# A hybrid decoder step on one core: the prompt's attention scores taken as two rounded products over 128 partitions

**Trace summary.** How to read it: one execution, slowest core, us unless ns; L and a number is a source line. 1 busy time by engine, 2 the same in 40 slices (tenths; PEclk the granted TensorE clock), 3 DMA queues, 4 the chain that set the end, 5 groups by cost and what they waited for, 6 DMA issues and landing times. The chain is left out here.

```text
span 4612.4 us, 68660 instructions
## 1 busy us (share of the span) xinstructions
PE 4024.9 (87%) x20727; PEld 2571.3 (56%) x20729; DVE 2216.7 (48%) x4207; ACT 1575.5 (34%) x3208; POOL 1160.0 (25%) x979
## 2 busy tenths in 40 slices
PE   6999998999979988967886487999999999999970
PEld 4444444555546665644443365667666666676650
DVE  1601984565545554535555423543444433434438
ACT  1001113454445444433432123443433433333420
POOL 0100000000013333320000374444444444444330
PEclk7999995896889999988887798999999999999985
DMA  3001321110029999991111426997888887786966
GB/s 102 19 22 60 104 66 55 37 38 1 10 91 403 396 390 400 378 357 64 64 59 52 132 92 189 260 280 199 223 223 224 239 206 182 184 212 159 284 134 207
DMA packets 352798, 784.16 MB, mean 170 GB/s; under 512 B 30696, under 2 KB 210280, under 8 KB 317286
## 3 DMA queue, kind: packets, MB, share of 16 engines
q0 software_dynamic: 118304, 470.93, 33.8%
q1 hardware_dynamic: 234318, 310.93, 20.4%
HBM read 642.81 MB, written 139.32 MB: 170 GB/s over the span
## 5 line engine op out<-in xcount | busy, mean ns | idle before, releaser
L1549 POOL DMA_INDIRECT y_s<-y_rows,scatter_now x322 | 542.5, 1685 | 414.8 <-DVE scatter_now L1718 247.7
L1608 PE MATMUL y_ps<-down_w,hiddenT 128*128 (+1 forms) x1416 | 642.4, 597 | 1.4 <-DVE y_rows L1719 1.4
L1617 PE MATMUL gate_up_ps<-gu_high,x_highT 128*128 128x512 f32 x1416 | 573.3, 405 | 31.2 <-DVE x_lowT L1700 21.0
L200 PE MATMUL p_bank<-xT,wcol 128*128 128x512 f32 (+1 forms) x1600 | 592.6, 530 | 5.1 <-DMA wcol<-in_w_in_dram 3.3
L1619 PE MATMUL gate_up_ps<-gu_high,x_lowT 128*128 128x512 f32 x1416 | 557.1, 393 | 0.0
L1618 PE MATMUL gate_up_ps<-gu_low,x_highT 128*128 128x512 f32 x1416 | 555.6, 392 | 0.0
L200 PEld LDWEIGHTS p_bank<-xT,wcol 128*128 128x128 f32 x1600 | 278.4, 191 | 301.7 <-issue 300.3
L1608 PEld LDWEIGHTS y_ps<-down_w,hiddenT 128*128 128x128 f32 x1416 | 256.3, 191 | 260.4 <-issue 259.6
L559 PE MATMUL scores<-k_head,q_head 64*128 64x512 f32 (+3 forms) x640 | 350.1, 683 | 24.3 <-DMA v_head<-out_dram 20.8
L1706 DVE TENSOR_TENSOR gu_low<-gu_raw,gu_high 128x1024 fp32r<-128x1024 f32 x260 | 301.1, 1220 | 115.2 <-ACT gu_high L1656 112.9
L1541 POOL DMA_INDIRECT x_rows<-x_s,gather_now x179 | 180.3, 1007 | 590.6 <-DVE gather_now L1694 511.5
(11 more groups left out here) (251 smaller groups left out, 5411.4 us busy)
## 6 DMA issues: line engine op xcount, KB each, us to landing
gu_raw<-in_w_gate_dram SPq DMA_DIRECT2D x64, 1024.0 KB, 11.9
gu_raw<-in_w_up_dram SPq DMA_DIRECT2D x64, 1024.0 KB, 15.6
down_w<-in_w_down_dram SPq DMA_DIRECT2D x64, 1024.0 KB, 6.7
wcol<-in_w_in_dram SPq DMA_DIRECT2D x20, 512.0 KB, 4.0
x_s<-x SPq DMA_DIRECT2D x17, 512.0 KB, 2.6
xin<-in_x_prompt_dram SPq DMA_DIRECT2D x16, 512.0 KB, 3.6
out_dram<-rows POOLq DMA_DIRECT2D x8, 1024.0 KB, 8.3
x_res<-in_x_prompt_dram SPq DMA_DIRECT2D x16, 512.0 KB, 4.4
```

Source lines behind the costliest of these rows:

```text
L200: mm = nc.tensor.matmul(bank[c][:, 0:n], wcol[u][:, k, :], xT[:, k, s:s + n], start=(k == 0), stop=(k == KT - 1))
L1549: pool.indirect_dma_start(out=g.y[half], out_offset=bass.IndirectOffsetOnAxis(ap=to[half][:], axis=0), in_=y[half][:], in_offset=None, com ...
L1608: mm = nc.tensor.matmul(y_ps[half][:], hT[:, k, :], down[:, w(half, k)], start=(k == 0), stop=(k == F // P - 1))
L1617: nc.tensor.matmul(out, x_high[:, k, :], both(gu_high, k), start=(k == 0), stop=False)
```

**Old kernel.**

| | us |
|---|---|
| median of three executions | 4586.09 |
| the profiled execution, its own time | 4614.3 |
| span of the trace | 4612.4 |
| granted TensorE clock, mean of the span | 0.906 of full |
| from 80 us to 684 us: products of the input projection | 604 |
| from 684 us to 704.5 us: no product | 20.5 |
| from 704.5 us to 1337.3 us: prompt attention | 632.8 |

**Computes.**

```python
p = x @ w_in                                  # q, k, v: 4 heads of 128; two halves of 512 for the conv module
def attn_map(qh, kh):                         # 64 columns of a head
    s = (qh @ kh.T) * 64 ** -0.5
    return softmax(where(causal, s, -1e30))
a = attn_map(q[..., :64], k[..., :64]) - lam * attn_map(q[..., 64:], k[..., 64:])
o = a @ v                                     # for every head, 2048 queries
```

**Change tried.** Each score product in float32 over 64 partitions is replaced by two products of type fp32r over 128 partitions. For a map, the stationary operand holds the rounded part of q in one half of the partitions and the rest of q in the other half. The moving operand is the rounded part of k, the same in both halves, in the first product, and the rest of k, the same in both halves, in the second. So all four part products are in the sum.

The parts are made in `in_projection`: ACT writes the rounded part of a chunk (one more copy, into the buffer `gate`, which the convolution module no longer needs then), POOL subtracts it from the feature in two halves of 1024 (into the two `xin` buffers) and stores all. `prompt_attention` loads twelve pieces of 64 partitions by 2048 for each head with POOL's queue in place of two loads on SP's. The buffers for the probabilities of map 1 are two in place of three.

```diff
@@ in_projection, ACT, keep_features
+                        if first < VF and s < SEQ:
+                            if c == 0:
+                                wait(act, parts_out, (2 * i + (u + first - QF)) * 48)
+                            nc.scalar.copy(feat_high[:, s:s + n].bitcast(F32R), bank[c][:, 0:n]).then_inc(high_ready, 1)
                         nc.scalar.copy(feat[u][:, s:s + n], bank[c][:, 0:n]).then_inc(feat_ready, 1)
@@ ACT, before the q features
+            act.wait_ge(glu_ready, H)
@@ POOL
-            def store_feature(i, first, to):
+            def store_feature(i, first, to, high, low):
                 for u in range(2):
+                    n, h = 2 * i + first + u - QF, 2 * i + u
                     pool.wait_ge(feat_ready, (2 * i + first + u + 1) * NCH)
-                    pool.dma_start(to[2 * i + u], feat[u][:]).then_inc(feat_stored[u], 16)
+                    pool.dma_start(to[h], feat[u][:]).then_inc(feat_stored[u], 16)
+                    pool.wait_ge(high_ready, 4 * (n + 1))
+                    pool.dma_start(high[h], feat_high.bitcast(F32R)).then_inc(parts_out, 16)
+                    for half in range(2):
+                        at = slice(half * D, (half + 1) * D)
+                        nc.gpsimd.tensor_tensor(feat_low[half].bitcast(F32R), feat[u][:, at], feat_high[:, at],
+                                                ALU.subtract).then_inc(low_ready, 1)
+                        pool.wait_ge(low_ready, 2 * n + half + 1)
+                        pool.dma_start(low[h, :, at], feat_low[half].bitcast(F32R)).then_inc(parts_out, 16)
+                    pool.wait_ge(parts_out, 48 * (n + 1))
@@ prompt_attention, loads
-                sp.dma_start(q[u][:], g.qT[h, :, 0:SEQ]).then_inc(head_in[u], 16)
-                sp.dma_start(k[u][:], g.kT[h, :, 0:SEQ]).then_inc(head_in[u], 16)
+        @block.gpsimd
+        def _(pool):
+            for h in range(H):
+                u = h % 2
+                if h >= 2:
+                    pool.wait_ge(pv_done, (h - 1) * GH + TURNS)
+                for m in range(2):
+                    of, top, low = (slice(a, a + HD) for a in (m * HD, 0, HD))
+                    pool.dma_start(q[u][m][top, :], g.q_high[h, of, :]).then_inc(parts_in[u], 16)
+                    pool.dma_start(q[u][m][low, :], g.q_low[h, of, :]).then_inc(parts_in[u], 16)
+                    for half in (top, low):
+                        pool.dma_start(k_high[u][m][half, :], g.k_high[h, of, :]).then_inc(parts_in[u], 16)
+                        pool.dma_start(k_low[u][m][half, :], g.k_low[h, of, :]).then_inc(parts_in[u], 16)
@@ PE
-                                mm = nc.tensor.matmul(b[:, 0:w], q[u][m * HD:(m + 1) * HD, qi * P:(qi + 1) * P],
-                                                      k[u][m * HD:(m + 1) * HD, c * 512:c * 512 + w],
-                                                      start=True, stop=not last)
+                                for first, k in ((True, k_high), (False, k_low)):
+                                    mm = nc.tensor.matmul(b[:, 0:w], q[u][m][:, qi * P:(qi + 1) * P],
+                                                          k[u][m][:, c * 512:c * 512 + w], start=first,
+                                                          stop=not (first or last))
```

More of the change, by code:

```diff
@@ L125, in in_projection @@
             "last_kept", "last_out", "conv_step", "conv_out", "feat_stored0", "feat_stored1", "rows_ps",
-            "rows_ready", "rows_out0", "rows_out1", "tail_out")
+            "rows_ready", "rows_out0", "rows_out1", "tail_out", "high_ready", "low_ready", "parts_out")
         x_in, w_arrived = (x_in0, x_in1), (w_in0, w_in1)
@@ L132, in in_projection @@
         QF, KF, VF = 2 * H, 3 * H, 4 * H
+        feat_high, feat_low = gate[:, 0:SEQ], [xin[half][:] for half in range(2)]
         sample = lambda i, a, b: units[i][:, PAST + SEQ:].rearrange("p (b r) -> p b r", r=EXT)[:, :, a:b]
@@ L393, in store_rows @@
                     pool.dma_start(to_sample[:, h:h + P], rows[u][0:TAIL, QT, :]).then_inc(rows_out[u], 16)
-            store_feature(0, QF, g.qT)
-            store_feature(1, QF, g.qT)
+            pool.wait_ge(tail_out, 16)
+            store_feature(0, QF, g.qT, g.q_high, g.q_low)
+            store_feature(1, QF, g.qT, g.q_high, g.q_low)
             pool.wait_ge(last_kept, 2)
@@ L402, in _ @@
             store_conv(0)
-            store_feature(0, KF, g.kT)
+            store_feature(0, KF, g.kT, g.k_high, g.k_low)
             store_rows(0, 0, g.k_prompt, g.k_sample)
             store_conv(1)
-            store_feature(1, KF, g.kT)
+            store_feature(1, KF, g.kT, g.k_high, g.k_low)
             store_rows(1, 0, g.k_prompt, g.k_sample)
@@ L413, in _ @@
             pool.wait_ge(conv_out, 16 * H)
+            pool.wait_ge(parts_out, 48 * 2 * H)
             for u in range(2):
@@ L458, in prompt_attention @@
         sb = lambda n, s, dt=F32: ctx.enter_context(nc.sbuf_tensor(n, s, dt))
-        q = [sb(f"q_head{u}", [P, SEQ]) for u in range(2)]
-        k = [sb(f"k_head{u}", [P, SEQ]) for u in range(2)]
+        q = [[sb(f"q_parts{u}_{m}", [P, SEQ], F32R) for m in range(2)] for u in range(2)]
+        k_high = [[sb(f"k_high{u}_{m}", [P, SEQ], F32R) for m in range(2)] for u in range(2)]
+        k_low = [[sb(f"k_low{u}_{m}", [P, SEQ], F32R) for m in range(2)] for u in range(2)]
         v = [sb(f"v_head{u}", [P, QT, P]) for u in range(2)]
         out = [sb(f"o_head{u}", [P, QT, P]) for u in range(2)]
-        prob = [[sb(f"prob{m}_{b}", [P, SEQ]) for m in range(2)] for b in range(3)]
+        prob0 = [sb(f"prob0_{b}", [P, SEQ]) for b in range(3)]
+        prob1 = [sb(f"prob1_{b}", [P, SEQ]) for b in range(2)]
+        prob = lambda m, qi: prob1[qi % 2] if m else prob0[qi % 3]
         turned = [sb(f"mix_turned{b}", [P, 512]) for b in range(2)]
@@ L475, in prompt_attention @@
         (in0, in1, scores_ready, part_max, row_max, bias_ready, exp_done, summed, inverted, coef_ready, mixed, ps_turned,
-         sb_turned, pv_done, o_kept, out_free, out0, out1) = sems(
+         sb_turned, pv_done, o_kept, out_free, out0, out1, parts0, parts1) = sems(
             nc, ctx, "head_in0", "head_in1", "scores_ready", "part_max", "row_max", "bias_ready", "exp_done", "summed",
             "inverted", "coef_ready", "mixed", "ps_turned", "sb_turned", "pv_done", "o_kept", "out_free",
-            "out_stored0", "out_stored1")
-        head_in, stored = (in0, in1), (out0, out1)
+            "out_stored0", "out_stored1", "parts_in0", "parts_in1")
+        head_in, stored, parts_in = (in0, in1), (out0, out1), (parts0, parts1)
         NCH = [qi // 4 + 1 for qi in range(QT)]
@@ L489, in prompt_attention @@
         E_FREE = 1
+        HEAD_DMAS = 12 * 16
         cut = lambda qi: (NCH[qi] + 2) // 2
@@ L548, in _ @@
                 for u in range(2):
-                    pe.wait_ge(head_in[u], 48 * i + 48)
+                    pe.wait_ge(head_in[u], 16 * i + 16)
+                    pe.wait_ge(parts_in[u], HEAD_DMAS * i + HEAD_DMAS)
                     for what, qi, m in steps():
@@ L576, in _ @@
                                             turn[n % TURNS][:, t * P:(t + 1) * P],
-                                            prob[qi % 3][0][:, c * 512 + t * P:c * 512 + (t + 1) * P], g.ident[:])
+                                            prob(0, qi)[:, c * 512 + t * P:c * 512 + (t + 1) * P], g.ident[:])
                                     mm.then_inc(ps_turned, 1)
@@ L625, in _ @@
                             w = (qi + 1) * P
-                            nc.vector.scalar_tensor_tensor(out=prob[b][0][:, 0:w], in0=prob[b][1][:, 0:w],
-                                                           scalar=coef[:, b:b + 1], in1=prob[b][0][:, 0:w],
+                            nc.vector.scalar_tensor_tensor(out=prob(0, qi)[:, 0:w], in0=prob(1, qi)[:, 0:w],
+                                                           scalar=coef[:, b:b + 1], in1=prob(0, qi)[:, 0:w],
                                                            op0=ALU.mult, op1=ALU.add).then_inc(mixed, 1)
@@ L1871, in build @@
     g.kT = scratch("kT_s", [H, P, TP])
+    g.q_high, g.q_low, g.k_high, g.k_low = (scratch(n, [H, P, SEQ], F32R)
+                                            for n in ("q_high_s", "q_low_s", "k_high_s", "k_low_s"))
     g.convT = scratch("convT_s", [H, P, TP])
```

4 lines of the change are left out of this document (2 added, 2 removed).

**Estimate beforehand.** PE was taken to bound prompt attention, with DVE next; PE and the convolutions bound the projection's end. 4614.3 - 138 (attention) + 12 (load) + 30 (projection) = 4518 us, less half of 28 gives 4505; range 4450 to 4605.

**After the run.** The kernel now needs 2.6% less time.

The changed kernel took 4472.6 us (median of four, 4469.7 to 4474.9), the kernel before beside it 4591.7 us (median of four); the ratio is 0.974, 95% interval 0.972 to 0.976. In the profiled executions the span of the trace went from 4612.4 to 4472.2 us, 140 us less.

| | before | after | difference |
|---|---|---|---|
| last product of the projection ends | 683.7 | 707.7 | +24.0 |
| first load of attention issued | 693.1 | 721.3 | +28.2 |
| first score product | 704.5 | 758.0 | load: 11.4, now 36.7, +25.3 |
| last product of attention ends | 1337.3 | 1196.9 | attention: 632.8, now 438.9, -193.9 |
| from there to the end of the span | 3275.1 | 3275.3 | +0.2 |

What follows compares the result with a forecast made beforehand.

Steps and rivals of the forecast that it cites:

- The projection, 30 us: End of the projection: making and storing the parts delays the later of two chains by 30 us.
- Both chains: Projection's end: PE's products, 27 us later, and DVE's convolutions, the last ending at 702 us; POOL's queue couples them.
- the three features named: Projection: PE waits 4 us at K0 (k's first feature) and 10 us each at K2 and V0 (k's third, v's first).
- The load, 12 us: Load of head 0 before attention: 6.3 MB of parts and 1 MB of v take 23 us, 12 more.
- Attention, a gain of 138: Prompt attention falls from 633 to 495 us: four heads 474 at full clock, plus 21 for slow clock.
- the step that added stalls to DVE's sum: Attention: 92 us of DVE work plus 10 of stalls make 102 us for a head's 16 blocks at full clock.
- The walk: Attention: one block period followed engine by engine; 11.0 us for n = 16 after scaling, 7.5 for n = 12.
- The clock, 21 us for 60 at 1.2 GHz: Attention: the clock falls in each head for 15 us, 60 in all, costing 21 us.
- The price of a microsecond at 1.2 GHz: Attention: each microsecond at 1.2 GHz costs about 0.35 us, as PE's doubled work exceeds DVE's sum.
- Half of the 28 us: Whole kernel: the profiled execution was 28 us above the median; half is taken off, 4518 becoming 4504 us.
- DVE stalls nothing, 440 us: Rival, attention: the rates hold and DVE never stalls; attention 440 us, the whole 4450 us, chance 0.06.
- The clock never comes back: Rival, attention: the clock stays at 1.2 GHz within each head; four heads 720 us, the whole about 4730, chance 0.10.

Runs made afterwards that it cites:

- the run that has it alone: The changed kernel's projection, making and storing the parts, with the attention of the kernel before; ratio 1.006 to the kernel before, 4625.5 us.
- padded kernel: The kernel before, float32 products kept, each map's q in a 128-partition buffer with zeros in 64; ratio 0.973, 4474.7 us against 4601.9.
- upper-half kernel: The changed kernel with both score products over only the upper 64 partitions, the rest of q left out; ratio 0.985 to the kernel before, 4541.5 us.

**Why the prediction was right, and where it was off.**

I predicted 4505 us with a range of 4450 to 4605; 4472.6 was measured. For a profiled execution the sum was 4518, and the profiled one took 4474 (span 4472.2). Two misses of opposite sign stand in that: attention gained 56 us more than forecast, the load cost 13 more. By its steps:

- **The projection, 30 us** (bounds 10 and 50): 28.2 in the profile, 27.4 in the run that has it alone. Both chains came as drawn: the first convolution's store 11 us late (10), the last store at 706 (702), the last product at 707.7 (711). PE's way there was another than drawn: it stood 3.1, 6.4 and 5.5 us at the three features named, for which I had 4, 10 and 10, and the clock was at 1.2 GHz for 17 us around these gaps, which I had only as an "if". A subtract took 2.36 us and not 1.9; beside a convolution the first of each feature took as long, the second 3.67; four features cost DVE about 18 us where 15 stood (82.5 + 80.2 + 2.9 for a slower first tap, less twice 73.8). The Trainium skill, "SBUF — State Buffer", on its two separate sides, lets a DVE operation with two SBUF inputs and a GpSimd operation that reads SBUF exclude each other for a whole instruction, and this run agrees: beside the taps four of eight subtracts took some 1.3 us more, and each of the eight cost DVE about 2.2 us, nearly its own length.
- **The load, 12 us**: 25.3. I multiplied the bytes by the old rate, 319 GB/s, and they came at 221. The bound I named, half rate at 35 us more, had the direction right, but I put it on POOL's queue; two runs show that neither queue nor type matters, and the packets show that the shape does.
- **Attention, a gain of 138** (bounds 67 and 159): 194, outside my bounds. The size failed in the step that added stalls to DVE's sum, and in the clock. A head's 16 blocks were to take 92 + 10 us at full clock and took 91.4 (heads 1 and 3); four heads of 10.6 us less are 42 of the 56 us. The tail, set at 16.5, is 17.6 between heads. That PE would no longer be the bound was right (62 us off PE bring 4.3). The walk gave 11.0 for n = 16, where 10.72 is measured, but 7.5 for n = 12, where the blocks took 6.95: the 0.4 us of stall that I gave to most blocks are not there. The sum of DVE itself was high too, as it held spacings in which DVE still waited for PE: 0.685 for a maximum that takes 0.645 back to back, 2.7 us in a head.
- **The clock, 21 us for 60 at 1.2 GHz**: 38 us, all in the small blocks or at a head's end. They cost little there: the blocks of heads 0 and 2, with 10.7 and 13.7 us of it, took 1.3 and 4.3 us longer than those of heads 1 and 3, some 6 us in all where 21 stood, which is the rest of the 56. (The kernel before had 280 us at 1.2 GHz, not 262: I had left out four stretches of 3.4 us and the edges of the others.) The reason given, that the saturated stretches would be 128-partition work, is what the padded kernel and the upper-half kernel show from both sides, the changes of partitions not separated. The price of a microsecond at 1.2 GHz, 0.35, was low for 64-partition products: 0.42 to 0.44 in two pairs of runs. The gaps at changes between 64 and 128 partitions, which I estimated at 0.3 us each and did not count, are worth 0.1 to 0.15 each by the padded kernel; the Trainium skill, "TensorEngine Tiling (Array Packing)", Key Properties, has them as drains of the engine, and that run agrees. They count where PE is the bound.
- **Half of the 28 us** between profiled execution and median: the medians differ by 119 and the profiles by 140, so 21 of it belonged to that execution, not 14. Its mean clock, 0.906, is that of the slowest executions of the kernel before.

The rivals: "DVE stalls nothing, 440 us" had a chance of 0.06, and attention took just that time, 439 us, though not quite by its mechanism: DVE does wait in the blocks of n = 14 to 16. A dearer load put the time back between this rival and the forecast. "The clock never comes back" was met for no kernel here, though the upper-half kernel shows how near it was for 64-partition products.

What I undervalued was the wider product itself: of 194 us in attention, 140 come without any rounded part, by giving float32 products 128 partitions, and these cost 3 us of load. The parts add 54 us in attention and cost 27 in the projection and 22 more in the load. That is why the padded kernel and the changed kernel end so close, at 4474.7 and 4472.6 us.

**What to carry to other kernels.**

When the granted clock is low in a stage whose TensorE is busy all the time, look at how many partitions its products use before making them cheaper: here zeros in the unused half cost no columns and gave 140 us. When a step is cheapened past the next engine, sum that engine from instructions that run back to back, not from spacings in which it waited. When one queue serves several chains that end together, moving the stores of one gains little (0 and 6 us here, 15 for both), and a transfer that fills 64 partitions has to be priced by packets of its own shape.

**What the runs showed of the hardware that I had not expected.**

- With products over 64 partitions in the mix the clock stayed at 1.2 GHz for stretches of 37 to 92 us, with PE busy for 98% of the time in all but one of them (88%); with products over 128 partitions, half of them zeros and in the same columns, it rose 4.6 us after the first.
- Packets of 8192 bytes took 609 to 646 ns in transfers over 64 partitions and 309 to 313 ns in transfers over 128, on either queue and for either type; one load that had both shapes had both times.
- Leaving out half of PE's score work gave fourteen stretches at 1.2 GHz in attention in place of six, 77.7 us in place of 38, while attention still got 4 us shorter.
